# PV matmuls that stream 128 columns instead of 65

### What does this kernel compute?

```python
def block(qblk):
    s = jnp.einsum('bqhgd,bkhd->bhgqk', qblk, kf)
    p = jax.nn.softmax(s, axis=-1)
    return jnp.einsum('bhgqk,bkhd->bqhgd', p, vf)
...
o_diff = diff_attention(dq, dk, dv, p, lam_init)
o_gqa = attend(gq, gk, gv, GQA_HEAD_DIM ** -0.5).reshape(b, t, -1)
o_ssm, hT_re, hT_im = ssm_mixer(u, h0_re, h0_im, p)
o_mla = attend(mq, mk, mv, (MLA_NOPE + MLA_ROPE) ** -0.5).reshape(b, t, -1)
mixed = jnp.concatenate([o_diff, o_gqa, o_ssm, o_mla], axis=-1).astype(h.dtype)
return mixed @ p['w_out'], own + (hT_re, hT_im)
```

### Which lines change?

Each PV matmul streams 128 columns of V: columns 0 to 63, and then columns 1 to 64 again. The column of ones ends up at 127, and the reciprocal reads it there. Columns 64 to 126 of each result are written and never read. The accumulators of four query parts take 512 floats of a bank instead of 260. The number of instructions and their order do not change.

```diff
-                    ops_ = psf(bo)[:, 0:nsub * 65].rearrange("p (s d) -> p s d", s=nsub)
+                    ops_ = psf(bo)[:, 0:nsub * 128].rearrange("p (s d) -> p s d", s=nsub)
...
-                                ins = hh.matmul(ops_[:, s_, :], lhsT=pT[pi][:, s_ * 128:(s_ + 1) * 128], rhs=V[:, kt, vh, :],
+                                ins = hh.matmul(ops_[:, s_, :], lhsT=pT[pi][:, s_ * 128:(s_ + 1) * 128], rhs=bass.AP(tensor=V.tensor, offset=V[:, kt, vh, :].offset,
+                                                             ap=[list(V.ap[0]), [1, 2], [1, 64]]),
                                                 start=(kk == 0 and s_ == 0), stop=(kk == nk - 1), skip_group_check=True)
...
-                    E("dve", lambda h_, ops_=ops_: h_.reciprocal(st_(48, 48 + nsub), ops_[:, :, 64]), [pk(bo)], [("st", 48)])
+                    E("dve", lambda h_, ops_=ops_: h_.reciprocal(st_(48, 48 + nsub), ops_[:, :, 127]), [pk(bo)], [("st", 48)])
```

### What does the profiler show before the change?

One profiled execution on the slowest core, in us unless ns is written; L12 is line 12 of the kernel. 1 busy time (PEld: TensorE's weight loads), 2 busy tenths in 40 slices (PEclk: granted clock), 3 DMA queues, 4 the chain that ended last, 5 costly groups with the idle time before them and its releaser, 6 DMA issues.

```text
span 4163.2 us, 58892 instructions; the slowest of 8 cores (4132.6 to 4163.2 us)
## 1 busy us (share of the span) xinstructions
PE 2806.6 (67%) x16898; PEld 1572.7 (38%) x16898; DVE 1544.5 (37%) x4493; ACT 1663.0 (40%) x3356; POOL 486.3 (12%) x728
## 2 busy tenths in 40 slices
PE   1342344675689667469925688976994678987696
PEld 0331331332238433224812233442482233443365
DVE  5944932444422444442234411224223521223322
ACT  2301203663420466243023476674303366675310
POOL 3432330011010001101000000110101000010100
PEclk8555556855799875579957755577996855567898
DMA  6536544112363211255350000125533000011742
GB/s 99 64 57 96 65 66 75 48 32 57 48 78 47 57 46 34 53 64 67 41 133 5 7 10 6 35 54 67 64 42 52 1 11 1 20 38 37 91 57 66
DMA packets 363136, 207.17 MB, mean 50 GB/s; under 512 B 138850, under 2 KB 342882, under 8 KB 362820
## 3 DMA queue, kind: packets, MB, share of 16 engines
q0 software_dynamic: 174720, 120.20, 22.0%
q1 hardware_dynamic: 188100, 83.20, 9.3%
HBM read 290.45 MB, written 33.10 MB: 78 GB/s over the span
## 4 chain that ended last, share of the span: by engine, by line
PE 54%; DMA 16%; issue 9%; ACT 9%; DVE 7%; POOL 2%; SPq 1%; DVEq 0%; ACTq 0%; POOLq 0%
PE ps L395 44%; PE ps L1124 6%; DMA arena<-mlp_w 5%; DMA ssm_scr_b<-arena 3%; ACT L376 2%; PE ps L407 2%; DVE arena L356 2%; ACT pT L376 2%; POOL arena L356 2%; DMA arena<-ssm_d 1%; PE ps L400 1%; DMA arena<-cdv 1%; DMA arena<-w_ada 1%; DVE tokf L356 1%; ACT hb L382 1%
## 5 line engine op out<-in xcount | busy, mean ns | idle before, releaser
L395 PE MATMUL ps<-arena 128*128 128x256 bf16 (+7 forms) x5376 | 1051.9, 329 | 181.0 <-DVE arena L356 120.0
L376 ACT ACTIVATE pT<-ps 128x512 bf16<-128x512 f32 (+1 forms) x1280 | 701.1, 555 | 701.3 <-PE ps L395 638.8
L395 PEld LDWEIGHTS ps<-arena 128*128 128x128 bf16 (+4 forms) x5376 | 565.2, 110 | 319.0 <-issue 210.5
L395 PE MATMUL ps<-actT,arena 128*128 128x512 bf16 x2048 | 477.2, 395 | 114.0 <-DMA arena<-mlp_w 101.5
L1124 PE MATMUL ps<-arena,pT 128*128 128x65 bf16 x3584 | 362.5, 235 | 116.1 <-ACT pT L376 88.7
L395 PE MATMUL ps<-arena,actT 128*128 128x512 bf16 (+1 forms) x1536 | 379.6, 401 | 66.0 <-DVE stat L430 23.0
L356 POOL TENSOR_TENSOR arena<-arena 128x128 f32<-128x128 f32 (+1 forms) x320 | 299.1, 935 | 979.7 <-DVE arena L356 765.6
L1124 PEld LDWEIGHTS ps<-arena,pT 128*128 128x128 bf16 x3584 | 240.4, 119 | 418.1 <-issue 405.8
L395 PEld LDWEIGHTS ps<-actT,arena 128*128 128x128 bf16 x2048 | 202.4, 101 | 384.7 <-issue 172.8
L376 ACT ACT_TABLE_LOAD x211 | 270.7, 1283 | 115.4 <-DMA arena<-ssm_log_dt 38.9
L356 DVE TENSOR_TENSOR arena<-arena 128x128 f32<-128x128 f32 (+6 forms) x384 | 244.1, 644 | 48.2 <-POOL arena L356 20.3
(11 more groups left out here) (166 smaller groups left out, 2819.6 us busy)
## 6 DMA issues: line engine op xcount, KB each, us to landing
arena<-mlp_w POOLq DMA_DIRECT2D x64, 512.0 KB, 6.3
arena<-mlp_w POOLq DMA_DIRECT2D x16, 2048.0 KB, 24.1
arena<-w_ada POOLq DMA_DIRECT2D x24, 1024.0 KB, 14.0
arena<-ssm_scr_b SPq DMA_DIRECT2D x256, 64.0 KB, 2.2
arena<-ssm_scr_f SPq DMA_DIRECT2D x128, 128.0 KB, 2.6
arena<-w_in POOLq DMA_DIRECT2D x4, 3776.0 KB, 25.8
ssm_scr_f<-arena SPq DMA_DIRECT2D x16, 512.0 KB, 14.2
ssm_scr_b<-arena SPq DMA_DIRECT2D x32, 256.0 KB, 7.8
```

What stands on the lines that cost most here:

```text
L376: return E("act", lambda h: h.activation(out=out, in_=in_, func=func, **kw), reads, writes, cost=ecost("act", fsz(out)) + (0.1 if accum_ou ...
L395: ins = h.matmul(out, lhsT=l, rhs=r, start=(i == 0), stop=(i == n - 1))
```

### How long did it take before?

| | |
|---|---|
| time, median of 2 runs | 4212.88 us (4175.98 to 4249.78) |
| profiled execution, its own time | 4164.2 us |
| its span, slowest core | 4163.2 us |
| PE busy | 2806.6 us (67%) |
| ACT busy | 1663.0 us (40%) |
| DVE busy | 1544.5 us (37%) |
| mean granted TensorE clock, slowest core | 0.706 |
| PV matmuls (L1124) | 3584, busy 362.5 us, 235 ns mean |
| chain that ended last | PE 54%, DMA 16%, ACT 9%, DVE 7% |

### What was predicted before the run?

TensorE was taken to bound sample-stage attention at 1.2 GHz; a higher clock around half the time would save about 80 us over 576 tiles, from about 4,200 to 4,120 us, range 4,035 to 4,275 us.

### Did it help?

The edit cost 2.5% of the run time.

| | before | after |
|---|---|---|
| time, median | 4195.15 us (10 runs) | 4300.41 us (11 runs) |
| ratio, 95% interval | | 1.0254 (1.0212 to 1.0296) |
| profiled execution, its own time | 4164.2 us | 4272.28 us |
| its span, slowest core | 4163.2 us | 4271.2 us |
| mean granted TensorE clock, slowest core | 0.706 | 0.708 |

The kernel became 2.5% slower, about 105 us. Every ratio in this document compares only executions that no slower state of the chip touched, with those of the kernel before timed in the same session, so it need not be the quotient of two medians. The page after has the same instruction counts; what grew is TensorE's busy time, by 134 us. In order: the page's busy times, its clock row in 40 slices, and its group of PV matmuls (count, busy us, mean ns, idle before).

What follows compares the result with a forecast made beforehand.

Steps and rivals of the forecast that it cites:

- TensorE sets the pace before the latent heads: Sample-stage attention: TensorE, busy 44.40 of 50 us against 35.24 for ScalarE, sets the pace at a clock of 0.50.
- What a PV matmul costs: Sample-stage key tile: 78 ns per PV matmul, 54 ns of it stream, the difference weight load; 128 columns stream 107 ns.
- a small price: Four PV matmuls of a key tile cost 0.11 us more if the weight load hides behind the longer stream.
- The larger of the two prices: Four PV matmuls of a key tile cost 0.21 us more if the weight load does not hide.
- the doubled PV stream lifts the clock: Sample-stage attention: fuller array use raises the clock around half the time, saving about 80 us over 576 tiles.
- one boundary: Sample-stage attention, 64-row to 96-row scores: clock 0.50 at 93% busy, then 0.73 at 83%, credited to fuller array use.
- The sum behind 4,120 us: Over 576 tiles, a tile goes from about 0.97 to 0.83 us, saving about 80 us from about 4,200 us.
- the latent heads and the prompt stage hardly move: Other engines set the pace in the latent heads and prompt stage, which move by 10 or 20 us at most.
- The other side: Clock stays 0.50, longer streams paid in full on TensorE: about 4,280 us; slower by over 2% had chance 0.24.

### Why was the prediction wrong?

The main cause of the outcome: TensorE sets the pace of the sample stage's attention as long as the scores contract 32 or 64 rows, it stays at a granted clock of 0.50 there (1.2 GHz), and each of the 63 added columns is paid at that clock. A tile, which is one score matmul (128 keys with 512 queries) and four PV matmuls (their exponentials with V), grows from 0.88 to 1.07 us in the timeline, as four PV matmuls stream for 0.427 us in place of 0.217 us. The stretches made of such tiles, 576 in both layers, grew by 97 us (329.5 to 378.2 us and 330.5 to 378.7 us), of the 105 us that the kernel lost. Two measurements bear it out directly. With the wider accumulator layout alone the kernel took 0.9985 of the time before (0.9951 to 1.0019). With 96 columns in place of 128 it took 1.0138 (1.0075 to 1.0200): half of the added columns, half of the loss. A third shows the condition: with the scores of all sample-stage heads taken over 96 rows, 65 and 128 columns took 4135.19 and 4137.18 us, but there the 128-column kernel was granted a clock of 0.84 to 0.86, and TensorE had slack: it waited 41.8 us of 250 for ScalarE's exponentials.

- **That TensorE sets the pace before the latent heads**, whose scores contract 96 rows, was right. In the trace after, its added time passes almost in full to the tile (0.22 us more from the first PV matmul to the next score matmul, 0.19 us more for the whole tile), and ScalarE waits longer for scores (120.0 us against 81.9 over the same 300 us).
- **What a PV matmul costs** was read wrongly. The prediction divided 0.31 us by four, 78 ns each, and took what exceeds the 54 ns stream for a weight load behind each one; so it left open a small price, 0.11 us a tile, if that load hid. From the first PV matmul to the next score matmul it is 0.43 us with 96 columns and 0.53 us with 128: each time the four streams plus one constant of about 0.1 us. The loads between PV matmuls were hidden already; the constant is one gap at the change to the score matmul. The larger of the two prices, 0.21 us, was the true one for the PV matmuls. By the Trainium skill, "TensorE: Matmul & The Clock Gate", section "Wait — 56ns, not 53.3ns?", back-to-back matmuls of 128 columns start 106.7 ns apart at the lower clock; an estimate from it for four is 0.427 us, and the trace's 0.53 us agrees once that gap is taken off.
- **That the doubled PV stream lifts the clock** is the step that failed, and it carried the sign of the forecast. The prediction had the clock up for about half of the tiles and 80 us saved. The clock is 0.50 from 2400 to 2750 us in the trace after, with TensorE busy for up to 98% of a stretch, and nothing is saved. The prediction argued from one boundary, where the clock rises as the scores go from 64 to 96 rows, and put it down to a fuller array. But more changes at that boundary. Scores over 64 rows leave a gap of about 0.11 us at each change to and from the PV matmuls, since their weight load starts only when the PV stream is over. With 128 columns and all sample-stage scores over 65 rows in place of 64, the gaps vanish (score to score 0.86 us against 1.08 us), and the kernel takes 4195.88 us instead of 4368.01 us, in part through a higher clock later in the stage. The Trainium skill, "TensorEngine Tiling (Array Packing)", section "Key Properties", says that changing the tiling mode drains TensorE; its section "Available Configurations" has tiles of 64 and of 32 rows as configurations of their own. The traces fit that, at about 0.11 us a change at the lower clock.
- **What the clock did** in place of it, in the part of the differential heads, which come first, and where the state-space scan's matmuls do not mix in yet: it stayed at 0.50 with 32, 64 and 65 rows and 128 columns, and also with 96 rows and 65 columns; it rose to 0.84 to 0.86 with 96 rows and 128 columns. So the doubled PV stream did come with a rise beside 96-row scores, but not beside the 32-row and 64-row scores of this kernel. Removing the gaps was not enough either (65 rows, 0.50). Once the scan's matmuls mix in, the kernels without gaps rise (0.66 with 96 rows and 65 columns, 0.80 with 65 rows and 128 columns), and the one with 64 rows and 128 columns stays at 0.50. Why the clock rises in one case and not in the other is left open.
- **The sum behind 4,120 us** has a slip of its own. It took a tile from 0.97 to 0.83 us, which is the mean of 0.97 and 0.70 us, so the half of the tiles left at the lower clock paid nothing for their added columns. With the prediction's own 0.11 to 0.21 us on that half, the mean is 0.89 to 0.94 us and the saving 17 to 46 us. Even with the clock up half of the time, its likeliest time should have been about 4,155 to 4,185 us.
- **That the latent heads and the prompt stage hardly move** was right. The sample stage's attention starts at 2370.05 us in place of 2361.88, so all in front of it adds 8 us. In the second layer the first 96-row score matmul starts at 3792.90 us in place of 3685.27, 108 us later, and the last PV matmul 112 us later, so the latent heads there add some 4 us.
- **The other side**, the clock at 0.50 and the streams paid in full, was named with 4,280 us. That case came, with 4300.41 us; it was given too small a chance, and the range, which ended at 4,275 us, left out even the 4,280 us.

### What carries over to other kernels?

Extra columns on TensorE are not free activity: while it sets the pace at the lower clock, each costs its stream (0.22 us measured for the 252 added columns of a tile, 0.87 ns each), and whether it buys the higher clock must be shown, not assumed. Before a clock is blamed or courted, take the pitch of unlike neighbours apart: a constant that does not grow with the columns is a gap at the change between them. And when one boundary in a trace seems to show a cause, list all that changes at it.

### What did the runs show of the hardware that was not expected?

- A score matmul over 64 rows between PV matmuls over 128 rows exposes two gaps, about 0.23 us a tile together at the lower clock (1.08 us for 0.853 us of streams). Over 65 rows it exposes none (0.86 us). The whole kernels took 4368.01 and 4195.88 us; the second also had a higher clock in the later part of the stage (0.80 against 0.50).
- With 96-row scores and 65 columns the clock was 0.50 in the part of the differential heads, and the kernel still took 0.9907 of the time before. With the gaps gone TensorE was busy for about 41 of 50 us there, against 44 before. With 96-row scores and 128 columns the clock was higher (0.766 against 0.717, each the mean of the slowest core), and no difference in time could be told: the higher clock made up for the added columns, and no more than that shows.
- TensorE can be busy for 98% of 50 us (48.90 of 50, with scores over 64 rows and 128 PV columns) at a granted clock of 0.50.
